# One stage for the gated projection that ends each layer

### What is the reference?

```python
def rms_norm_2(x, gain):
    xf = x.astype(jnp.float32)
    y = xf * lax.rsqrt(jnp.mean(xf * xf, axis=-1, keepdims=True) + EPS)
    return (y * gain.astype(jnp.float32)).astype(x.dtype)

for i in range(DEPTH_2):                      # 2 layers
    ...                                       # four mixers give mix
    h = h + mix @ w_out[i]
    c = rms_norm_2(h, norm_ffn[i])
    ...                                       # layer 0: dense FFN; layer 1: top 2 of 8 experts
    gate = jax.nn.sigmoid(rms_norm_2(h, ple_norm[i]) @ ple_w_gate[i])   # 1024 x 1024
    h = h + (p[i] @ ple_w_proj[i]) * gate                               # 256 x 1024
```

### What was edited?

The projection's pieces are streamed ahead of the gate's. `p` is loaded in the stage of the product with `w_out`, and turned and split there, beside the matmuls. The last stages of a layer become one: TensorE turns the raw tokens (the gain goes in with the copies out of PSUM), multiplies the projection, then the gate in two halves of 512 columns; ScalarE sums the squares in the meantime, and the reciprocal of each row's norm is the scale of the sigmoid, which reads PSUM. Product, sum and, after the last layer, the store follow by halves of the columns.

The diff, its core (`make_his`, `make_los`, `three_passes`, `take_early` and `use_table` are as before):

```diff
--- before.py
+++ after.py
@@ -363,8 +363,8 @@
             wd = A["moe_w_down_2"][0].rearrange("e (c f) d -> e c f d", f=FF)
             Experts(lambda e, c, w=wg: w[e, c], lambda e, c, w=wu: w[e, c], lambda e, c, w=wd: w[e, c],
                     N_EXP2, FF_STEPS)
+        stream_matrix(A["ple_w_proj_2"][i])
         stream_matrix(A["ple_w_gate_2"][i])
-        stream_matrix(A["ple_w_proj_2"][i])
 
     RAW, FINE = ws.RAW, ws.FINE
     params_loaded = S("params_loaded")
@@ -2406,7 +2406,6 @@
 
         transposes([mix[:, h, k * P:(k + 1) * P] for k in range(KT) for h in range(HALVES)], P,
                    flat(xT))
-        product(xT, KT, D, add_to=x)
 
 
 
@@ -2837,7 +2836,31 @@
     for layer in range(LAYERS):
         with ExitStack() as L2:
             hybrid_mixers(layer, L2)
-
+        ple = ExitStack()
+        pr = tmp(ple, "pr", [P, HALVES, PLE])
+        pT = tmp_split(ple, "pT", [P, PLE // P, SEQ])
+        p_turned, p_hi, p_lo = S("transposed"), S("hi_ready"), S("lo_copied")
+
+        def turn_p(e):
+            yield from idle(3)
+            e.wait_ge(params_loaded.sem, params_loaded.total)
+            for k in range(PLE // P):
+                for h in range(HALVES):
+                    last = pe.transpose(bank(4)[:, (2 * k + h) * P:(2 * k + h + 1) * P], pr[:, h, k * P:(k + 1) * P], ident)
+            p_turned.inc(last)
+
+        def low_p(e):
+            yield from idle(6)
+            e.wait_ge(p_hi.sem, p_hi.at(1))
+            p_lo.inc(v.tensor_tensor(flat(pT)[1], bank(4), flat(pT)[0].bitcast(F32), ALU.subtract))
+
+        def high_p(e):
+            yield from idle(5)
+            e.wait_ge(p_turned.sem, p_turned.at(1))
+            p_hi.inc(sc.copy(flat(pT)[0], bank(4)))
+
+        product(xT, KT, D, add_to=x, loads=[(pr[:], A["p_2"][layer, 0].rearrange("(h p) d -> p h d", p=P))],
+                beside=(turn_p, low_p, high_p))
 
         moe_x = ExitStack()
         xn = tmp(moe_x, "xn_moe", [P, HALVES, D])
@@ -2876,39 +2899,122 @@
         moe_x.close()
 
 
+
+
         with ExitStack() as st:
-            pr = tmp(st, "pr", [P, HALVES, PLE])
             proj, gate = tmp(st, "proj", [P, HALVES, D]), tmp(st, "gate", [P, HALVES, D])
-            normed_T(x, g_ple2[layer], xT)
-            product(xT, KT, D, copy_to=gate,
-                    loads=[(pr[:], A["p_2"][layer, 0].rearrange("(h p) d -> p h d", p=P))])
-            pT = tmp_split(st, "pT", [P, PLE // P, SEQ])
-            transposes([pr[:, h, k * P:(k + 1) * P] for k in range(PLE // P) for h in range(HALVES)], P,
-                       flat(pT))
-            product(pT, PLE // P, D, copy_to=proj, table=SIGMOID)
-            gates = S("gates_ready")
+            junk = tmp(st, "x_squares", [P, HALVES, D])
+            ss, rms, rinv = (tmp(st, n, [P, HALVES]) for n in ("ss", "rms", "rinv"))
+            got = take(2 + KT)
+            proj_pieces, gate_pieces = got[:2], [got[2:6], got[6:10]]
+            early = take_early()
+            last_layer = layer == LAYERS - 1
+            turned_x, x_hi, x_lo, p_copied, sq, act, rms_done, gates, dve, x_done = (S(n) for n in (
+                "transposed", "hi_ready", "lo_copied", "projection_copied", "squares_summed", "act_chain", "rms_done",
+                "gates_ready", "dve_chain", "x_updated"))
+            stored = S("output_stored")
             with stage() as block:
-                sync_stage(block)
+                @block.sync
+                def _(sp):
+                    issue_loads(sp)
+                    if last_layer:
+                        for c in range(2):
+                            sp.wait_ge(x_done.sem, x_done.at(HALVES * (c + 1)))
+                            stored.inc(sp.dma_start(out[0].rearrange("(h p) d -> p h d", p=P)[:, :, c * FF:(c + 1) * FF],
+                                                    x[:, :, c * FF:(c + 1) * FF]), 16)
+                        sp.wait_ge(stored.sem, stored.total)
+
+                @block.tensor
+                def _(e):
+                    for b in range(4):
+                        for m in range(4):
+                            k, h = 2 * b + m // 2, m % 2
+                            last = pe.transpose(bank(b)[:, m * P:(m + 1) * P], x[:, h, k * P:(k + 1) * P], ident)
+                        turned_x.inc(last)
+                    for c, p in enumerate(proj_pieces):
+                        e.wait_ge(lo_ready, p.n + 1)
+                        w = [raw_view(r, FINE, (p.n, 0), 2, FF) for r in (ring_hi, ring_lo)]
+                        for k in range(2):
+                            for h in range(HALVES):
+                                last = three_passes(bank(4 + 2 * c + h), [t[:, k, h * P:(h + 1) * P] for t in pT],
+                                                    [w_[:, k, :] for w_ in w], k == 0, k == 1)
+                        last.then_inc(used, 1)
+                    for c in range(2):
+                        e.wait_ge(x_lo.sem, x_lo.at(4))
+                        for q, p in enumerate(gate_pieces[c]):
+                            e.wait_ge(lo_ready, p.n + 1)
+                            w = [raw_view(r, FINE, (p.n, 0), 2, FF) for r in (ring_hi, ring_lo)]
+                            for a in range(2):
+                                k = 2 * q + a
+                                for h in range(HALVES):
+                                    last = three_passes(bank(2 * c + h), [t[:, k, h * P:(h + 1) * P] for t in xT],
+                                                        [w_[:, a, :] for w_ in w], k == 0, k == KT - 1)
+                            last.then_inc(used, 1)
 
                 @block.scalar
                 def _(e):
-                    gates.inc(sc.activation(gate[:], gate[:], ACT.Sigmoid))
-                    if layer < LAYERS - 1:
+                    make_his(e, not_early(proj_pieces))
+                    for b in range(4):
+                        e.wait_ge(turned_x.sem, turned_x.at(b + 1))
+                        for m in range(2):
+                            k = 2 * b + m
+                            last = sc.activation(xT[0][:, k, :], bank(b)[:, m * SEQ:(m + 1) * SEQ], ACT.Copy,
+                                                 scale=g_ple2[layer][:, k:k + 1])
+                        x_hi.inc(last)
+                    make_his(e, gate_pieces[0][:2])
+                    use_table(LOG_EXP)
+                    for h in range(HALVES):
+                        sq.inc(sc.activation(junk[:, h, :], x[:, h, :], ACT.Square, accum_out=ss[:, h:h + 1]))
+                    for c, p in enumerate(proj_pieces):
+                        e.wait_ge(used, p.n + 1)
+                        p_copied.inc(sc.copy(proj[:, 1, c * FF:(c + 1) * FF], bank(5 + 2 * c)))
+                        make_his(e, gate_pieces[0][2 + c:3 + c])
+                    e.wait_ge(sq.sem, sq.at(HALVES))
+                    act.inc(sc.activation(rms[:], ss[:], ACT.Ln, scale=1.0 / D, bias=eps))
+                    e.wait_ge(act.sem, act.total)
+                    rms_done.inc(sc.activation(rinv[:], rms[:], ACT.Exp, scale=-0.5))
+                    use_table(SIGMOID)
+                    make_his(e, gate_pieces[1])
+                    e.wait_ge(rms_done.sem, rms_done.at(1))
+                    for c in range(2):
+                        if c:
+                            make_his(e, early)
+                        e.wait_ge(used, gate_pieces[c][-1].n + 1)
+                        for h in range(HALVES):
+                            gates.inc(sc.activation(gate[:, h, c * FF:(c + 1) * FF], bank(2 * c + h), ACT.Sigmoid,
+                                                    scale=rinv[:, h:h + 1]))
+                    if not last_layer:
                         use_table(LOG_EXP)
 
                 @block.vector
                 def _(e):
-                    step = make_step(e)
-                    e.wait_ge(gates.sem, gates.at(1))
-                    step(v.tensor_tensor(gate[:], gate[:], proj[:], ALU.mult))
-                    step(v.tensor_tensor(x[:], x[:], gate[:], ALU.add))
-
-    stored = S("output_stored")
-    with stage() as block:
-        @block.sync
-        def _(sp):
-            stored.inc(sp.dma_start(out[0].rearrange("(h p) d -> p h d", p=P), x[:]), 16)
-            sp.wait_ge(stored.sem, stored.total)
+                    make_los(e, not_early(proj_pieces))
+                    for b in range(4):
+                        e.wait_ge(x_hi.sem, x_hi.at(b + 1))
+                        for m in range(2):
+                            k = 2 * b + m
+                            last = v.scalar_tensor_tensor(out=xT[1][:, k, :], in0=bank(b)[:, m * SEQ:(m + 1) * SEQ],
+                                                          scalar=g_ple2[layer][:, k:k + 1], in1=xT[0][:, k, :].bitcast(F32),
+                                                          op0=ALU.mult, op1=ALU.subtract)
+                        x_lo.inc(last)
+                    make_los(e, gate_pieces[0][:2])
```

(17 more changed lines are left out.)

### Where does the old version spend its time?

The page is one execution under the profiler, slowest core; times in us unless marked ns, Lnnn a source line. Parts: engine busy times, 40 slices in busy tenths (PEclk is TensorE's granted clock), DMA queues, the critical chain, the costliest instruction groups (busy, mean ns, idle before and its releaser), DMA issues. The chain is left out here.

```text
span 2577.1 us, 37120 instructions
## 1 busy us (share of the span) xinstructions
PE 2282.6 (89%) x11988; PEld 1866.7 (72%) x11988; DVE 1873.6 (73%) x2069; ACT 1535.1 (60%) x1995; POOL 48.5 (2%) x61
## 2 busy tenths in 40 slices
PE   7987579998888699976987579999999999999995
PEld 6776467775676599974765468888888888888874
DVE  4654588886665545554666559999999999999984
ACT  4543278885542344434532348787878777777773
POOL 0000000000001100000002000000000000000000
PEclk9988889999896799997986789999999999999997
DMA  8433079997530065543620059999999999999980
GB/s 293 126 124 105 9 298 374 348 350 254 161 120 1 17 214 187 187 132 102 198 82 1 25 198 372 333 377 333 375 338 374 337 375 331 363 352 354 358 319 21
DMA packets 280137, 593.81 MB, mean 230 GB/s; under 512 B 26048, under 2 KB 39264, under 8 KB 279904
## 3 DMA queue, kind: packets, MB, share of 16 engines
q1 hardware_dynamic: 280032, 592.44, 64.6%
HBM read 591.32 MB, written 1.05 MB: 230 GB/s over the span
## 5 line engine op out<-in xcount | busy, mean ns | idle before, releaser
L407 DVE TENSOR_TENSOR ring_lo<-ring,ring_hi 128x1024 fp32r<-128x1024 f32 (+1 forms) x1120 | 1338.4, 1216 | 327.6 <-ACT ring_hi L402 270.5
L402 ACT ACTIVATE ring_hi<-ring 128x1024 fp32r<-128x1024 f32 (+1 forms) x1120 | 1165.0, 1055 | 519.0 <-PE psum L425 459.4
L423 PE MATMUL psum<-ring_hi,xg_hi 128*128 128x512 f32 x896 | 356.4, 398 | 5.9 <-PEq L189 3.5
L425 PE MATMUL psum<-ring_hi,xg_lo 128*128 128x512 f32 x896 | 351.0, 392 | 0.0
L424 PE MATMUL psum<-ring_lo,xg_hi 128*128 128x512 f32 x896 | 350.6, 391 | 0.0
L423 PE MATMUL psum<-ring_hi,xT_hi 128*128 128x512 f32 (+2 forms) x512 | 201.7, 394 | 19.9 <-PEq L189 13.8
L423 PEld LDWEIGHTS psum<-ring_hi,xg_hi 128*128 128x128 f32 x896 | 169.4, 189 | 40.1 <-issue 3.7
L424 PE MATMUL psum<-ring_lo,xT_hi 128*128 128x512 f32 (+2 forms) x512 | 198.3, 387 | 0.0
L425 PE MATMUL psum<-ring_hi,xT_lo 128*128 128x512 f32 (+2 forms) x512 | 198.0, 387 | 0.0
L425 PEld LDWEIGHTS psum<-ring_hi,xg_lo 128*128 128x128 f32 x896 | 169.2, 189 | 36.4
L424 PEld LDWEIGHTS psum<-ring_lo,xg_hi 128*128 128x128 f32 x896 | 169.6, 189 | 33.9
(11 more groups left out here) (473 smaller groups left out, 3264.5 us busy)
## 6 DMA issues: line engine op xcount, KB each, us to landing
ring<-in_moe_w_gate_dram SPq DMA_DIRECT2D x224, 512.0 KB, 5.3
ring<-in_moe_w_up_dram SPq DMA_DIRECT2D x224, 512.0 KB, 5.4
ring<-in_moe_w_down_dram SPq DMA_DIRECT2D x224, 512.0 KB, 4.9
ring<-in_w_in_dram SPq DMA_DIRECT2D x76, 512.0 KB, 5.1
ring<-in_w_gate_dram SPq DMA_DIRECT2D x64, 512.0 KB, 4.9
ring<-in_w_up_dram SPq DMA_DIRECT2D x64, 512.0 KB, 5.4
ring<-in_w_down_dram SPq DMA_DIRECT2D x64, 512.0 KB, 5.3
ring<-in_ffn_w_gate_dram SPq DMA_DIRECT2D x28, 512.0 KB, 4.0
```

Source lines behind the costliest of these rows:

```text
L402: sc.activation(raw_view(ring_hi, FINE, num, a, width), raw_view(ring, RAW, num, a, width), ACT.Copy) \
L407: v.tensor_tensor(raw_view(ring_lo, FINE, num, a, width), raw_view(ring, RAW, num, a, width), raw_view(ring_hi, FINE, num, a, width).bitca ...
L423: pe.matmul(out_, lhsT[0], rhs[0], start=start, stop=False)
L425: return pe.matmul(out_, lhsT[1], rhs[0], start=False, stop=stop)
```

### How fast was the old version?

| | |
|---|---|
| median of 3 executions | 2573.93 us (2570.99 to 2575.66) |
| the profiled execution's own time | 2578.92 us |
| its span | 2577.1 us |
| TensorE matmul busy | 2282.6 us, 89% |
| VectorE busy | 1873.6 us, 73% |
| ScalarE busy | 1535.1 us, 60% |
| mean granted TensorE clock | 0.928 |

### What was expected?

Bound taken: a chain of barrier-separated stages at each layer's end, with TensorE waiting. Savings of 16.5 and 14.7 us less a price of 1.8 gave 29.4 net; 2573.9 - 29.4 = 2544.5, predicted 2545 us, range 2538 to 2554.

### Faster or slower?

New time over old: 0.9874, so faster.

The changed kernel took 2541.63 us (median of 4 executions, 2533.29 to 2547.37) against 2573.47 us (2570.99 to 2575.66): ratio 0.9874, 95% interval 0.9845 to 0.9903, so 31.8 us less. Beside the experiments it was run again: 2541.94 us against 2572.18 us, ratio 0.9887 (0.9870 to 0.9904). The profiled execution was itself the longest of the first four, 2547.37 us, with a span of 2545.8 us.

A forecast was written before the change was run, and what follows sets the result against it.

The forecast's parts named there:

- Step 1: Last stage of both second-block layers: time is a chain of seven barrier-separated stages, not a throughput, with TensorE waiting between products.
- Step 2: TensorE in the merged stage: 16 transposes 3.7 us, 24 projection matmuls 5.9, gate 23.7, other work lying under matmuls.
- Step 3: Behind the last gate matmul: 3.7 us left of a 7.1 us elementwise chain; half the 4.3 us store, about 3.5.
- Step 4: Layer ends: the last layer's comes near 2560.6 us, 16.5 earlier; the first layer's near 1197.5, 14.7 saved.
- Step 5: Price in each output product, where TensorE sets the pace: four transposes of p, about 0.9 us each product, 1.8 in all.
- Step 6: Clock staying at 0.50 through the merged stage: up to 58.8 us more, ending near 2603; slower by over 0.2% given 0.02.

### Why was the prediction right, and where terms were off?

**The cause.** The end of each layer is taken here from VectorE's last split ahead of it to the next stage's first square, or to the end of the span. In these two stretches TensorE had stood idle for 42.0 us, in a chain of waits, and now stands idle for 12.5; together they shrank from 110.9 to 75.3 us. Undone one at a time, the parts of the change gave back these lengths in the two layers together, each read from one trace: two barriers put back inside the merged stage 9.5 us, the elementwise end and the store at full width 8.1, p turned in a stage of its own 6.2, the transposes waiting for the norm 4.6. Undone together they gave back 27.2 of 35.6 us, and the whole kernel took 24 us more. That they add, to within 1.3 us in the first layer and 2.5 in the last, is shown; no part carries most of it. For one of them the whole time shows no gain: with p turned in a stage of its own the kernel took 2540.15 us, the changed one 2541.63 and, run again, 2541.94.

The other 8.4 us were not run apart; what follows is read from rows. The trace before had, in each layer, 1.8 us from the end of the norm's exponential to the first transpose (the multiplication by the norm and a barrier), where with all four parts undone there is 0.1. From the last matmul to the next square, or to the store's issue, it took 9.2 us in the first layer and 8.1 in the last, against 7.4 and 7.1 with all four undone. TensorE's busy time in the two ends was 2.6 us longer. These make 3.4 + 2.8 + 2.6 = 8.8, near enough to the 8.4. The rows of the kernel before, last layer, from the timelines of ScalarE and TensorE (the store's issue is at 2572.83):

```profile
2522.69 0.20 ACT L532 ACTIVATE rinv<-rms 128x2 f32<-128x2 f32 x1
2524.67 3.65 PE L479 MATMUL psum<-consts,xn 128*128 128x128 f32 x16 [9.27 <-PEq L189]
...
2564.36 0.39 PE L425 MATMUL psum<-ring_hi,pT_lo 128*128 128x512 f32 x1
```

**Step 1: the end of a layer is a chain of seven stages, with TensorE waiting.** Right but for the count, which holds for the last layer; the first has six, without the store. With all four parts back TensorE's idle time in the ends rose from 12.5 to 36.2 us, and its busy time only from 62.8 to 66.3.

**Step 2: 3.7 + 5.9 + 23.7 us for transposes, projection and gate, from the first transpose to the last gate matmul.** The order and the absence of waits were right. The last layer measured 3.3 + 5.6 + 21.9. The mis-sized term is the gate's: 23.7 us was taken whole from the trace before, where it contained a slow beginning, 0.43 us from matmul to matmul in place of 0.23. Now the transposes and the projection stand ahead of it, and the gate ran at the full rate from its first matmul, 21.9 us in both layers.

**Step 3: 3.7 us for what is left of the elementwise end, 3.5 for half the store.** Right: 3.5 and 3.4. At full width this end cost 3.6 us more in the first layer and 4.5 in the last, the store included.

**Step 4: 16.5 us saved in the last layer and 14.7 in the first.** The traces show 19.2 and 16.4; the gate's term explains 1.8 in each layer. The other 0.9 us of the last layer are transposes, projection, elementwise end and store, each a little shorter than in the sum; in the first layer a projection of 6.8 us, 0.9 longer than in the sum, took such gains back.

**Step 5: 0.9 us in each layer for turning p beside the product with the output weights.** This price is mis-sized, and put at one place only. In the product one piece of eight is released after 3.19 us in place of 2.72, so 0.47 us in each layer. But in the first layer the feed-forward network behind it takes 264.3 to 264.4 us wherever p is turned there, and 262.2 where it is not; the difference is TensorE's busy time for the same 1696 matmuls, with a granted clock of 0.83 in place of 1.00 over ten us near the start. Why the clock falls there is not shown; that it goes with p's place is, as turning p in a stage of its own takes it away. That makes 3.1 us in all in place of 1.8.

**Step 6: a granted clock that stays low through the merged stage, as the way to a slower kernel, given little weight.** It did not come: the granted clock over the ends was 0.91 and 0.90, up from 0.82 and 0.77. It is not the main gain either: TensorE's busy time fell by 6.1 of the 35.6 us, a part of that being the transposes that moved out.

**The total.** Predicted were 29.4 us less, 31.2 saved and 1.8 paid; measured were 31.8 in the first set of executions and 30.2 in the second. In the traces the ends save 35.6 us and p costs 3.1, so 32.5. Saving and price were both put too low, by 4.4 and 1.3 us; that the errors offset in part, and that the total came nearer than the saving did, is luck. The two traced spans differ by 31.3 us: 32.5 less the 1.4 by which the changed kernel's execution was later at an instruction ahead of all that was edited, so 31.1. That is one trace of the kernel before, of an execution of 2578.9 us, above its median, and the code ahead of the change moves by several us from one execution to the next.

### What carries over to other kernels?

Where a short stage's engines are all far from full, count the idle time of the engine that has the most work, and cut at each wait that ends it: a statistic that can be applied to the product's output need not stand ahead of the product, an operand known early can be prepared beside an earlier product (here it saved 6.2 us in the ends and cost 3.1 elsewhere, and the whole time does not show that it pays), and elementwise work goes by halves under the next half's matmuls. Undo the parts one by one, and together, and compare lengths in the trace, of the changed stage and of the stages behind each place that was edited: here a whole execution varied by more than some of the parts are worth, and a part of a price stood in a stage without an edit.

### What was not expected of the hardware?

- The same unchanged instruction, the first square of the first expert block's norm, which stands ahead of all that was edited, began between 284.1 and 291.5 us in eight traces, of the kernel before, the changed one (two) and five with parts of the change undone. A few microseconds of the whole time are thus no evidence for an edit behind it; the ends of the layers in the two traces of the changed kernel agreed to 0.2 us.
- Behind a gap the matmuls of 512 columns began at 0.43 us from start to start and went over to 0.23, nearly two to one, as the two levels of 1.2 and 2.4 GHz are: the granted clock was 0.50 from the first transpose to 1170.07, and 1.00 from there to the end of the projection. TensorE's timeline of the changed kernel, first layer, where the transposes had begun at 1164.09:

```profile
1168.39 0.63 PE L425 MATMUL psum<-ring_hi,pT_lo 128*128 128x512 f32 x1
1168.81 0.63 PE L423 MATMUL psum<-ring_hi,pT_hi 128*128 128x512 f32 x1
...
1174.87 0.39 PE L423 MATMUL psum<-ring_hi,xT_hi 128*128 128x512 f32 x1
1175.10 0.39 PE L424 MATMUL psum<-ring_lo,xT_hi 128*128 128x512 f32 x1
```

In the last layer of the same execution the projection ran at the full rate from its first matmul, at a granted clock of 1.00, after the same transposes at 0.50 and a gap of 4.8 us where the first layer had 5.9. The same work thus cost 6.8 us in one layer and 5.6 in the other. The Trainium skill, page "TensorE: Matmul & The Clock Gate", section "Part 1: The HAM clock gate", has the number of slow matmuls at a kernel's start vary from run to run (6, 11 or 14 of the same kernel). Here it differed between two layers of one run, six against none, and did not vary from run to run: the changed kernel run again had six and none in the same layers.
